# Moving each sub-layer's pre-norm, sub-tile by sub-tile, beside the output projection ahead of it

## The chip, the cores and the metric

The kernel runs on the 8 cores of one Trainium2 chip, all with the same program. The metric is the device time in microseconds of the slowest core; lower is better. Each core takes one of the 8 prompt sequences and 16 of the 128 sample sequences.

## What is computed

One layer of a hybrid decoder, for 2048 prompt rows and 64 sample rows per core, width 1024. Each of three sub-layers has a norm ahead of it and a norm behind it:

```python
def rmsnorm(x, w):
    y = xf * lax.rsqrt(jnp.mean(xf * xf, axis=-1, keepdims=True) + EPS)
    return (y * w.astype(jnp.float32)).astype(x.dtype)

def layer(x, ...):
    x = x + 0.5 * rmsnorm(swiglu(rmsnorm(x, n_ffn1_pre), wg, wu, wd), n_ffn1_post)
    mix, new = mixer(rmsnorm(x, n_mix_pre), ...)
    x = x + rmsnorm(mix, n_mix_post)
    x = x + 0.5 * rmsnorm(swiglu(rmsnorm(x, n_ffn2_pre), ...), n_ffn2_post)
```

`swiglu` is `(silu(x @ wg) * (x @ wu)) @ wd` with an inner width of 2816. The mixer projects its input, runs a recurrent branch (RG-LRU) and a state-space branch (SSD) over the sequence, merges them under two gates and ends in an output projection 1024 by 1024.

## The kernel before, in words

The prompt is cut into 4 tiles of 512 rows; the sample rows are a fifth, small tile behind them. The loop over tiles (L840) loads `X` (4 sub-tiles of 128 rows, one 2 MB transfer on the queue of POOL), calls `ffn` (L391), `mixer` (L433), `ffn`, and stores `X` to `yp`, again on POOL's queue.

Every sub-layer begins with `rmsnorm_T` (L360): for each sub-tile ScalarE squares the rows and sums (L363), one square root (L365) and one reciprocal (L366) serve all four, and then for each sub-tile VectorE multiplies by the factor and the weight into `xnb` (L369), TensorE transposes it in eight blocks (L374), and ScalarE copies the bank into `XNT` (L375), from which all matmuls of the sub-layer read. There is one `xnb` buffer.

Every sub-layer ends in a loop over the four sub-tiles: TensorE writes the output projection of a sub-tile into two PSUM banks `p0` and `p1` (an FFN has 44 matmuls per sub-tile, L428; the mixer has 16, L806), and `post_norm_res` (L378) squares both banks on ScalarE (L379, L380), forms the factor (L381 to L383), multiplies on VectorE (L385) and adds into `X` (L388).

Between sub-layers of the prompt there are three kinds of boundary, named here A (first FFN to mixer, 4 times), B (mixer to second FFN, 4 times) and C (second FFN to the next tile's first FFN, 3 times).

Each engine takes its instructions in the order in which the Python code issues them. Waits are set by a small recorder (`Eng.op`, L90): a buffer (`Buf`) remembers who wrote and read it last, and `X` is one such buffer. Two weight buffers `nw` take turns for the norm weights, which POOL loads (L357). Matmul weights go through a ring of four slots (`wnext`, L310): in the first tile POOL loads and casts them and SP stores a copy to scratch, in later tiles SP loads the copy. `wd_load` (L329) does so for the FFN's down-projection. Scratch buffers in the arena are laid out anew at each sub-layer's start and wait for all that was issued before (`snapshot`, L141).

Of the kernel before, what the change touches and what calls it, by code (L numbers as in the profile page):

```python
# [203 lines left out]
def build(nc, NPT=4, DO_SAMPLE=True, DEBUG=False):  # L204
# [149 lines left out]
    def load_nw(idx):  # L354
# [3 lines left out]
        return nw  # L358

    def rmsnorm_T(Pt, NS, nidx):  # L360
        nw = load_nw(nidx)
        for s in range(NS):
            A(lambda h: h.activation(out=JUNK.t[0:Pt, :], in_=X.t[0:Pt, s, :], func=AF.Square, accum_out=SS.t[0:Pt, s:s + 1]),  # L363
              [X.b], [JUNK.b, SS.b])
        A(lambda h: h.activation(out=RS.t[0:Pt, 0:NS], in_=SS.t[0:Pt, 0:NS], func=AF.Sqrt, scale=1.0 / D, bias=EPS), [SS.b], [RS.b])  # L365
        V(lambda h: h.reciprocal(out=RS.t[0:Pt, 0:NS], in_=RS.t[0:Pt, 0:NS]), [RS.b], [RS.b])  # L366
        for s in range(NS):
            xb = XNB[0]
            V(lambda h: h.scalar_tensor_tensor(out=xb.t[0:Pt, :], in0=X.t[0:Pt, s, :], scalar=RS.t[0:Pt, s:s + 1], in1=nw.t[0:Pt, :],  # L369
                                               op0=ALU.mult, op1=ALU.mult), [X.b, RS.b, nw.b], [xb.b])  # L370
            bk = K.bank()
            psb = bk.t[:].bitcast(BF16)
            for c in range(8):
                TR(psb[:, c * 128:c * 128 + Pt], xb.t[0:Pt, c * 128:(c + 1) * 128], IDB.t[0:Pt, 0:Pt], [xb.b, IDB.b], bk, inc=(c == 7))  # L374
            A(lambda h: h.activation(out=XNT.t[:, :, s * 128:s * 128 + Pt], in_=psb.rearrange("p (c t) -> p c t", c=8)[:, :, 0:Pt], func=AF.Copy),  # L375
              [bk.b], [XNT.b])
# [609 lines left out]
```

How the kernel before makes its waits and increments, by code:

```python
    def need(self, sid, val):  # L59
        if val <= 0:
            return
        if self.is_pe and sid == self.sid:
            return
        if self.seen.get(sid, 0) >= val:
            return
        self.h.wait_ge(self.K.sems[sid], val)
        self.seen[sid] = val
# [22 lines left out]
    def op(self, fn, reads=(), writes=(), inc=True):  # L90
        self._deps(reads, writes)
        ins = fn(self.h)
        if inc:
            self.cnt += 1
            ins.then_inc(self.sem, 1)
            tok = (self.sid, self.cnt)
        else:
            tok = (self.sid, self.cnt + 1)
        self._upd(tok, reads, writes)
        self.K.nins += 1
        return ins
# [1 line left out]
    def dma(self, out, in_, reads=(), writes=(), add=False):  # L103
        self._deps(reads, writes)
        i = self.di % len(self.dsems)
        self.di += 1
        self.need(self.dsid[i], self.dcnt[i])
        ins = self.h.dma_start(out=out, in_=in_)
        self.dcnt[i] += 16
        ins.then_inc(self.dsems[i], 16)
        tok = (self.dsid[i], self.dcnt[i])
        self._upd(tok, reads, writes, add=add)
        self.K.nins += 1
        return ins
```

## Time and profile before

| what | us |
|---|---|
| median of 3 runs | 4761.4 (4756.6 to 4930.7) |
| profiled execution, its own time | 4760.2 |
| its span on the slowest core (5) | 4759.1 |
| spans of the eight cores | 4739.7 to 4759.1 |
| TensorE matmuls, weight loads: busy | 2801.7 (59%), 1445.2 (30%) |
| VectorE, ScalarE, POOL: busy | 1842.8 (39%), 1467.9 (31%), 147.1 (3%) |
| mean granted TensorE clock, share of full speed | 0.778 |

The times of rows are microseconds from the start of the span. PE is TensorE, PEld its weight loads, DVE VectorE, ACT ScalarE; "L347" is the line of the kernel that issued an instruction (the helper `MM` for all matmuls, `TR`, L350, for all transposes, L108 for all transfers). In a timeline a row has start, duration, engine, line, operation, tiles and count, and in brackets the idle time of the engine ahead of it with what ended it. The granted clock has two levels, 1.0 (2.4 GHz) and 0.5 (1.2 GHz); a figure between is a mean over the stretch.

### The profile page before, as it was taken

To read this page: it belongs to the slowest core of one execution; us is meant where nothing else is said; L and a number is where in the kernel's file an instruction comes from. 1 tells how busy PE (TensorE), PEld (TensorE's weight loads), DVE (VectorE), ACT (ScalarE), POOL (GpSimd) and SP (SyncE) were. 2 spreads that over 40 slices of the span, in tenths; PEclk is the share of its full clock that TensorE was granted. 3 is DMA by queue.
4 is the path that set the end of the run, shared out by engine and by line. 5 is a ranking of instruction groups with operands and counts; after the bars stand their busy time and mean duration, and the time that the engine had idled before them with its cause. 6 is when DMAs were issued, how large, how long until landed. Compare 5 with 4: busy or idle time off the path is not lost.

```text
span 4759.1 us, 46363 instructions; the slowest of 8 cores (4739.7 to 4759.1 us)
## 1 busy us (share of the span) xinstructions
PE 2801.7 (59%) x13909; PEld 1445.2 (30%) x13909; DVE 1842.8 (39%) x3217; ACT 1467.9 (31%) x2942; POOL 147.1 (3%) x192
## 2 busy tenths in 40 slices
PE   4455555565665555787755547867564467533544
PEld 1122233222332233333322333333133333222433
DVE  1023765220223755322237553222365632114550
ACT  1036422120227422122275221222752212136211
POOL 1100000011000000000000000000000000000000
PEclk8777876877887876988878678888796788755656
DMA  8934800698311100243212001432120014244546
GB/s 175 182 70 92 166 1 0 97 189 201 142 71 63 67 1 0 93 168 129 77 55 81 1 0 67 170 118 111 36 102 0 1 49 164 96 173 151 163 124 211
DMA packets 200580, 458.85 MB, mean 96 GB/s; under 512 B 12834, under 2 KB 134442, under 8 KB 169517
## 3 DMA queue, kind: packets, MB, share of 16 engines
q1 hardware_dynamic: 54720, 321.00, 18.4%
q0 software_dynamic: 112592, 118.11, 14.1%
q10 hardware_dynamic: 33024, 16.78, 1.3%
q8 instruction: 117, 1.92, 0.2%
q14 instruction: 127, 1.04, 0.1%
HBM read 428.79 MB, written 91.62 MB: 109 GB/s over the span
## 4 chain that ended last, share of the span: by engine, by line
PE 43%; DVE 18%; ACT 16%; DMA 14%; issue 7%; DVEq 1%; POOL 1%; ACTq 0%; SPq 0%; POOLq 0%
PE bank L347 38%; DMA ring<-wg 5%; PE bank L350 4%; DVE arena L463 4%; DMA ring<-wscr 3%; DVE sst L691 2%; ACT junk L755 1%; ACT arena L475 1%; DVE xnb L369 1%; DVE arena L691 1%; ACT junk L363 1%; ACT L510 1%; ACT L506 1%; ACT arena L575 1%; DMA arena<-sss 1%
## 5 line engine op out<-in xcount | busy, mean ns | idle before, releaser
L347 PE MATMUL bank<-xnt,ring 128*128 128x512 bf16 (+1 forms) x6080 | 1278.1, 375 | 180.7 <-DMA ring<-wu 116.6
L347 PEld LDWEIGHTS bank<-xnt,ring 128*128 128x128 bf16 x6080 | 566.9, 109 | 846.4 <-issue 368.6
L347 PE MATMUL bank<-arena 128*128 128x512 bf16 (+5 forms) x2688 | 441.9, 311 | 149.9 <-DMA arena<-wd 48.5
L421 DVE TENSOR_TENSOR arena<-arena,bank 128x512 bf16<-128x512 f32 x182 | 124.9, 686 | 763.1 <-PE bank L347 623.5
L463 DVE SCALAR_TENSOR_TENSOR arena<-arena,pf 128x512 f32<-128x512 f32 (+1 forms) x600 | 394.8, 658 | 64.1 <-DVE arena L463 0.9
L347 PEld LDWEIGHTS bank<-arena 128*128 128x128 bf16 (+3 forms) x2688 | 230.0, 101 | 432.6 <-issue 264.6
L350 PE MATMUL bank<-idb,arena 128*128 128x128 bf16 (+2 forms) x680 | 78.5, 275 | 439.2 <-DVE arena L761 275.5
L420 ACT ACTIVATE arena<-bank 128x512 f32<-128x512 f32 x182 | 108.5, 596 | 678.2 <-PE bank L347 678.1
L347 PE MATMUL bank<-arena,const 128*128 128x512 f32 (+2 forms) x340 | 185.3, 641 | 144.7 <-DVE arena L712 106.4
L347 PE MATMUL bank<-arena,ring 128*128 128x512 bf16 (+1 forms) x960 | 203.8, 369 | 73.2 <-DMA ring<-wscr 35.9
L350 PE MATMUL bank<-idb,xnb 128*128 128x128 bf16 (+1 forms) x408 | 50.3, 302 | 309.6 <-DVE xnb L369 309.6
L347 PE MATMUL bank<-arena,rgw 128*128 128x512 bf16 (+1 forms) x80 | 33.9, 524 | 312.8 <-ACT arena L491 289.4
L350 PEld LDWEIGHTS bank<-idb,arena 128*128 128x128 bf16 (+2 forms) x680 | 61.0, 129 | 475.3 <-issue 475.3
L347 PE MATMUL bank<-ones,arena 128*128 128x1 f32 x512 | 111.3, 352 | 147.6 <-DVE arena L631 147.6
L719 ACT ACTIVATE arena<-bank 128x512 f32<-128x512 f32 (+1 forms) x136 | 79.5, 584 | 382.4 <-PE bank L347 382.4
L691 DVE SCALAR_TENSOR_TENSOR sst<-sst,arena,bank 128x128 f32<-128x128 f32 x256 | 88.8, 347 | 178.8 <-PE bank L347 150.1
L347 PEld LDWEIGHTS bank<-ones,arena 128*128 128x128 f32 x512 | 110.4, 332 | 149.2 <-issue 149.2
L347 PE MATMUL bank<-const 128*128 128x512 f32 (+1 forms) x272 | 153.7, 650 | 0.0
L475 ACT ACTIVATE arena<-bank 128x512 f32<-128x512 f32 (+1 forms) x200 | 104.5, 523 | 139.3 <-PE bank L347 128.8
L347 PEld LDWEIGHTS bank<-arena,ring 128*128 128x128 bf16 x960 | 88.8, 108 | 177.1 <-issue 98.3
L350 PEld LDWEIGHTS bank<-idb,xnb 128*128 128x128 bf16 (+1 forms) x408 | 38.5, 136 | 324.7 <-issue 324.7
L347 PE MATMUL bank<-ring,xnt 128*128 128x512 bf16 (+2 forms) x680 | 128.8, 348 | 11.5 <-ACT arena L513 9.8
(159 smaller groups left out, 3281.0 us busy)
## 6 DMA issues: line engine op xcount, KB each, us to landing
ring<-wscr SPq DMA_DIRECT2D x192, 1024.0 KB, 5.4
wscr<-ring SPq DMA_DIRECT2D x48, 1024.0 KB, 7.5
arena<-wdscr SPq DMA_DIRECT2D x88, 512.0 KB, 6.4
arena<-sss POOLq DMA_DIRECT2D x16, 1024.0 KB, 9.5
o_sss<-arena ACTq DMA_DIRECT2D x16, 1024.0 KB, 6.5
nw<-nv POOLq DMA_DIRECT2D x30, 512.0 KB, 5.8
ring<-win POOLq DMA_DIRECT2D x12, 1024.0 KB, 9.9
ring<-wg POOLq DMA_DIRECT2D x22, 512.0 KB, 15.2
```

The source lines that it names most:

```text
L347: return pe.op(lambda h: h.matmul(out, lhsT, rhs, start=start, stop=stop), reads, [bk.b], inc=stop)
L350: return pe.op(lambda h: h.transpose(out, in_, ident), reads, [bk.b], inc=inc)
L363: A(lambda h: h.activation(out=JUNK.t[0:Pt, :], in_=X.t[0:Pt, s, :], func=AF.Square, accum_out=SS.t[0:Pt, s:s + 1]), [X.b], [JUNK.b, SS.b])
L369: V(lambda h: h.scalar_tensor_tensor(out=xb.t[0:Pt, :], in0=X.t[0:Pt, s, :], scalar=RS.t[0:Pt, s:s + 1], in1=nw.t[0:Pt, :], op0=ALU.mult, ...
L420: A(lambda h: h.activation(out=sg.t[:, 0:W_], in_=pg.t[:, 0:W_], func=AF.Silu), [pg.b], [sg.b])
L421: V(lambda h: h.tensor_tensor(out=HT.t[:, fc0:fc0 + nb, :].rearrange("p a b -> p (a b)"), in0=sg.t[:, 0:W_], in1=pu.t[:, 0:W_], op=ALU.mul ...
L463: V(lambda h: h.scalar_tensor_tensor(out=XC.t[:, 0:T_], in0=wk.t[:, k * sh:k * sh + T_], scalar=PF.t[:, base_w + cidx * 4 + k:base_w + cid ...
L475: A(lambda h: h.activation(out=wk.t[:, 3 * sh:3 * sh + T_], in_=bk.t[:, 0:T_], func=AF.Copy), [bk.b], [wk.b])
L506: A(lambda h: h.activation(out=t_sa.t[:, 0:T_], in_=pa.t[:, 0:T_], func=AF.Sigmoid, bias=PF.t[:, PF_BA + c:PF_BA + c + 1]), [pa.b, PF.b], ...
L510: A(lambda h: h.activation(out=t_a.t[:, 0:T_], in_=t_sa.t[:, 0:T_], func=AF.Exp, scale=NSP8.t[:, c:c + 1]), [t_sa.b, NSP8.b], [t_a.b])
L691: V(lambda h: h.scalar_tensor_tensor(out=Sn.t[:, hc, :], in0=Sb.t[:, hc, :], scalar=CD.t[:, hc * nseq + b:hc * nseq + b + 1], in1=bk.t[:, ...
L719: A(lambda h: h.activation(out=LT.t[0:Pq, :, :].rearrange("p a b -> p (a b)"), in_=bks.t[0:Pq, 0:4 * Pq], func=AF.Exp), [bks.b], [LT.b])
```

## The change

`rmsnorm_T` is split into `rms_part`, the whole pre-norm of one sub-tile, with its own small buffers per sub-tile, its own square root and reciprocal, and two `xnb` buffers. `X` is tracked as four buffers `XB`. `ffn` and `mixer` get a callback `after_sub`: behind the output-projection matmuls of sub-tile s they issue the callback for sub-tile s-1 and only then the post-norm of s; the callback for the last sub-tile comes at the end. For a prompt tile `aft1` and `aft2` issue the pre-norm of the mixer and of the second FFN. `aft3` stores the sub-tile to `yp` on ScalarE's queue, loads the next tile's sub-tile into the same place on POOL's queue, and issues the next tile's first pre-norm for it. The sample tile keeps the order it had. In the mixer the buffer `t_a` becomes the same as `t_sa`.

```diff
-    XNB = [K.sb("xnb0", [128, D], BF16)]
+    XB = [Buf("xb%d" % i) for i in range(4)]
+    SSs = [K.sb("ss_%d" % i, [128, 1], F32) for i in range(4)]
+    RSs = [K.sb("rs_%d" % i, [128, 1], F32) for i in range(4)]
+    XNB = [K.sb("xnb%d" % i, [128, D], BF16) for i in range(2)]
...
+    def rms_part(Pt, s, nw):
+        ss, rs = SSs[s], RSs[s]
+        A(lambda h: h.activation(out=JUNK.t[0:Pt, :], in_=X.t[0:Pt, s, :], func=AF.Square, accum_out=ss.t[0:Pt, 0:1]),
+          [XB[s]], [JUNK.b, ss.b])
+        A(lambda h: h.activation(out=rs.t[0:Pt, 0:1], in_=ss.t[0:Pt, 0:1], func=AF.Sqrt, scale=1.0 / D, bias=EPS), [ss.b], [rs.b])
+        V(lambda h: h.reciprocal(out=rs.t[0:Pt, 0:1], in_=rs.t[0:Pt, 0:1]), [rs.b], [rs.b])
+        xb = XNB[s % 2]
+        V(lambda h: h.scalar_tensor_tensor(out=xb.t[0:Pt, :], in0=X.t[0:Pt, s, :], scalar=rs.t[0:Pt, 0:1], in1=nw.t[0:Pt, :],
+                                           op0=ALU.mult, op1=ALU.mult), [XB[s], rs.b, nw.b], [xb.b])
+        bk = K.bank()
+        psb = bk.t[:].bitcast(BF16)
+        for c in range(8):
+            TR(psb[:, c * 128:c * 128 + Pt], xb.t[0:Pt, c * 128:(c + 1) * 128], IDB.t[0:Pt, 0:Pt], [xb.b, IDB.b], bk, inc=(c == 7))
+        A(lambda h: h.activation(out=XNT.t[:, :, s * 128:s * 128 + Pt], in_=psb.rearrange("p (c t) -> p c t", c=8)[:, :, 0:Pt], func=AF.Copy),
+          [bk.b], [XNT.b])
...
-        rmsnorm_T(Pt, NS, npre)
+        if not pre_done:
+            rmsnorm_T(Pt, NS, npre)
...
+            if after_sub is not None and s >= 1:
+                after_sub(s - 1)
             post_norm_res(Pt, s, p0, p1, nwp, YT, 0.5)
+        if after_sub is not None:
+            after_sub(NS - 1)
...
-            t_sa, t_sx, t_a, t_mu, t_h, t_gg = R_["sa"], R_["sx"], R_["a"], R_["mu"], R_["h"], R_["gg"]
+            t_sa, t_sx, t_mu, t_h, t_gg = R_["sa"], R_["sx"], R_["mu"], R_["h"], R_["gg"]
+            t_a = t_sa
...
-        io.dma(X.t[:, :, :], xp[t0:t0 + 512, :].rearrange("(s p) d -> p s d", p=128), writes=[X.b])
-        ffn(0, 512, 128, 4, 0, 1)
-        mixer(512, 128, 4, 1, ti == 0, PC)
-        ffn(1, 512, 128, 4, 4, 5)
-        io.dma(yp[t0:t0 + 512, :].rearrange("(s p) d -> p s d", p=128), X.t[:, :, :], reads=[X.b])
+        if ti == 0:
+            for s_ in range(4):
+                io.dma(X.t[:, s_, :], xrows(xp, t0, s_), writes=[XB[s_]])
...
+        def aft1(s_):
+            if nw_mix[0] is None:
+                nw_mix[0] = load_nw(2)
+            rms_part(128, s_, nw_mix[0])
...
+        def aft3(s_, t0=t0, last=(ti + 1 == NPT)):
+            act.dma(xrows(yp, t0, s_), X.t[:, s_, :], reads=[XB[s_]])
+            if not last:
+                if nw_nx[0] is None:
+                    nw_nx[0] = load_nw(0)
+                io.dma(X.t[:, s_, :], xrows(xp, t0 + 512, s_), writes=[XB[s_]])
+                rms_part(128, s_, nw_nx[0])
+
+        ffn(0, 512, 128, 4, 0, 1, pre_done=(ti > 0), after_sub=aft1)
+        mixer(512, 128, 4, 1, ti == 0, PC, pre_done=True, after_sub=aft2)
+        ffn(1, 512, 128, 4, 4, 5, pre_done=True, after_sub=aft3)
```

On ScalarE, at the end of tile 0's first FFN, the order before is this (`junk` takes the squares that are only summed; L379, L380 and L382 are a post-norm, L363, L365 and L375 the pre-norm of the mixer):

```order
L379 ACTIVATE junk,ss_24<-bank 128x512
L380 ACTIVATE junk,ss_24<-bank 128x512
L382 ACTIVATE rs_25<-ss_24 128x1
L379 ACTIVATE junk,ss_24<-bank 128x512
L380 ACTIVATE junk,ss_24<-bank 128x512
L382 ACTIVATE rs_25<-ss_24 128x1
L363 ACTIVATE junk,ss<-x 128x1024 x4
L365 ACTIVATE rs<-ss 128x4
L375 ACTIVATE xnt<-bank 128x8x128 x4
```

And this is the changed order there (L385, L386 and L388 are now the post-norm; L365, L367 and L376 the pre-norm of one sub-tile):

```order
L385 ACTIVATE junk,ss_33<-bank 128x512
L386 ACTIVATE junk,ss_33<-bank 128x512
L388 ACTIVATE rs_34<-ss_33 128x1
L365 ACTIVATE junk,ss_11<-x 128x1024
L367 ACTIVATE rs_15<-ss_11 128x1
L376 ACTIVATE xnt<-bank 128x8x128
L385 ACTIVATE junk,ss_33<-bank 128x512
L386 ACTIVATE junk,ss_33<-bank 128x512
L388 ACTIVATE rs_34<-ss_33 128x1
```

The copy into `XNT` of a sub-tile has moved from behind all post-norms to between its own post-norm and the next one.

At the end of tile 0's second FFN the order before on ScalarE reads as the first one above. In the changed kernel a store stands in each round there as well:

```order
L388 ACTIVATE rs_34<-ss_33 128x1
L108 DMA yp<-x 128x1024
L365 ACTIVATE junk,ss_11<-x 128x1024
L367 ACTIVATE rs_15<-ss_11 128x1
L376 ACTIVATE xnt<-bank 128x8x128
L385 ACTIVATE junk,ss_33<-bank 128x512
L386 ACTIVATE junk,ss_33<-bank 128x512
```

The store has moved here from POOL's queue, and the square behind it reads the next tile's rows.

On POOL's queue, from the last weight load of tile 0 to the loads of tile 1's norm weights (`nw_8` and `nw_9` are the two weight buffers), with what left marked - and what came marked +:

```order
 L108 DMA arena<-wd 128x2x1024 x4
-L108 DMA yp<-x 128x4x1024
-L108 DMA x<-xp 128x4x1024
+L108 DMA nw_8<-nv 128x1024
+L108 DMA x<-xp 128x1024 x4
```

One load of 2 MB behind one store of 2 MB has become four of 512 KB, and each of them waits for its own store on the other queue.

## Rows read from the trace of the kernel before

**Rows 1.** The page's chain that ended last: shares by engine.

```profile
PE 43%; DVE 18%; ACT 16%; DMA 14%; issue 7%; DVEq 1%; POOL 1%; ACTq 0%; SPq 0%; POOLq 0%
```

**Rows 2.** Table of waits: who <- releaser; us in total, times, longest.

```profile
PE bank L350 <- DVE xnb L369: 309.6, 51, 35.9
```

**Rows 3.** Timeline of TensorE around the first A, tile 0.

```profile
300.66 1.01 PE L350 MATMUL bank<-idb,xnb 128*128 128x128 bf16 x8 [12.02 <-DVE xnb L369]
303.32 1.01 PE L350 MATMUL bank<-idb,xnb 128*128 128x128 bf16 x8 [1.64 <-DVE xnb L369]
...
310.96 1.44 PE L347 MATMUL bank<-xnt,ring 128*128 128x512 bf16 x3 [1.32 <-ACT xnt L375]
```

**Rows 4.** Timeline of ScalarE around the first A, tile 0.

```profile
260.31 0.60 ACT L380 ACTIVATE junk<-bank 128x512 bf16<-128x512 f32 x1 [5.99 <-PE bank L347]
...
288.80 0.60 ACT L380 ACTIVATE junk<-bank 128x512 bf16<-128x512 f32 x1 [4.01 <-PE bank L347]
...
293.50 1.06 ACT L363 ACTIVATE junk<-x 128x1024 bf16<-128x1024 f32 x1 [3.46 <-DVE x L388]
...
298.46 0.21 ACT L365 ACTIVATE rs<-ss 128x4 f32<-128x4 f32 x1
301.77 1.02 ACT L375 ACTIVATE xnt<-bank 128x1024 bf16<-128x1024 bf16 x1 [3.10 <-PE bank L350]
...
309.79 1.02 ACT L375 ACTIVATE xnt<-bank 128x1024 bf16<-128x1024 bf16 x1 [1.63 <-PE bank L350]
```

**Rows 5.** Timeline of VectorE around the first A, tile 0.

```profile
264.99 1.22 DVE L388 SCALAR_TENSOR_TENSOR x<-arena,x 128x1024 f32<-128x1024 f32 x1
...
292.13 1.23 DVE L388 SCALAR_TENSOR_TENSOR x<-arena,x 128x1024 f32<-128x1024 f32 x1
```

**Rows 6.** Stretch: busy us (instructions) of five engines, PEclk, DMA, GB/s.

```profile
300.00:311.00 11.00, 4.08 (x33) 3.16 (x34) 4.26 (x4) 4.10 (x4) 0.88 (x1) 0.50 0.65 132
```

**Rows 7.** Timeline of ScalarE around B, tile 1.

```profile
2020.23 0.60 ACT L380 ACTIVATE junk<-bank 128x512 bf16<-128x512 f32 x1 [1.09 <-PE bank L347]
...
2022.84 0.60 ACT L379 ACTIVATE junk<-bank 128x512 bf16<-128x512 f32 x1
...
2023.68 0.60 ACT L380 ACTIVATE junk<-bank 128x512 bf16<-128x512 f32 x1
...
2037.24 1.06 ACT L363 ACTIVATE junk<-x 128x1024 bf16<-128x1024 f32 x1 [3.46 <-DVE x L388]
```

**Rows 8.** Timeline of TensorE around B, tile 1.

```profile
2054.69 1.86 PE L347 MATMUL bank<-xnt,ring 128*128 128x512 bf16 x4 [1.32 <-ACT xnt L375]
```

**Rows 9.** Timeline of ScalarE around C, tile 1 to 2.

```profile
2144.18 0.60 ACT L380 ACTIVATE junk<-bank 128x512 bf16<-128x512 f32 x1 [4.12 <-PE bank L347]
```

**Rows 10.** Timeline of TensorE around C, tile 1 to 2.

```profile
2211.87 3.57 PE L347 MATMUL bank<-xnt,ring 128*128 128x512 bf16 x8 [1.32 <-ACT xnt L375]
```

**Rows 11.** Transfers: queue, operation, count, KB each, median us from issue to landing.

```profile
x<-xp POOLq DMA_DIRECT2D x4, 2048.0 KB, 8.4
...
yp<-x POOLq DMA_DIRECT2D x4, 2048.0 KB, 7.5
...
x<-xs POOLq DMA_DIRECT2D x4, 64.0 KB, 2.4
ys<-x POOLq DMA_DIRECT2D x4, 64.0 KB, 2.2
```

**Rows 12.** Timeline of POOL's queue around B, tile 0.

```profile
999.05 0.54 POOL L108 DMA_DIRECT2D nw<-nv  x1 [1.73 <-DVE arena L385]
...
1027.19 0.90 POOL L108 DMA_DIRECT2D ring<-wg  x1 [3.13 <-PE bank L347]
```

**Rows 13.** Timeline of TensorE in tile 0's second FFN.

```profile
1066.01 8.81 PE L347 MATMUL bank<-xnt,ring 128*128 128x512 bf16 x32 [11.04 <-DMA ring<-wu]
```

**Rows 14.** The chain that ended last, in order of time, behind tile 3.

```profile
4107.79 1.24 DVE x L388
...
4109.61 7.76 DMA yp<-x
```

More of the change, by code:

```diff
@@ L362, in rmsnorm_T @@
         for s in range(NS):
[L363 to L376, printed above, removed]
+            rms_part(Pt, s, nw)
     def post_norm_res(Pt, s, p0, p1, nw, YT, scale):
@@ L388, in post_norm_res, with ffn @@
         V(lambda h: h.scalar_tensor_tensor(out=X.t[0:Pt, s, :], in0=YT.t[0:Pt, :], scalar=scale, in1=X.t[0:Pt, s, :],
-                                           op0=ALU.mult, op1=ALU.add), [YT.b, X.b], [X.b])
-    def ffn(fi, T_, Pt, NS, npre, npost):
+                                           op0=ALU.mult, op1=ALU.add), [YT.b, XB[s]], [XB[s]])
+    def ffn(fi, T_, Pt, NS, npre, npost, pre_done=False, after_sub=None):
         AR.reset()
@@ L430, in ffn, with mixer @@
                        fc == 0, fc == NFC - 1, [HT.b, WDp[fc // 2].b], ph)
+            if after_sub is not None and s >= 1:
+                after_sub(s - 1)
             post_norm_res(Pt, s, p0, p1, nwp, YT, 0.5)
-    def mixer(T_, Pt, NS, nseq, first, cst):
+        if after_sub is not None:
+            after_sub(NS - 1)
+    def mixer(T_, Pt, NS, nseq, first, cst, pre_done=False, after_sub=None):
         sh = nseq
@@ L448, in mixer @@
         XCBs = [AR.alloc("xcb%d" % i, [128, T_], BF16) for i in range(2)]
-        RT = [{n: AR.alloc("t_%s%d" % (n, i), [128, T_], F32) for n in ("sa", "sx", "a", "mu", "h", "gg")} for i in range(2)]
-        rmsnorm_T(Pt, NS, 2)
+        RT = [{n: AR.alloc("t_%s%d" % (n, i), [128, T_], F32) for n in ("sa", "sx", "mu", "h", "gg")} for i in range(2)]
+        if not pre_done:
+            rmsnorm_T(Pt, NS, 2)
         nwp = load_nw(3)
@@ L808, in mixer @@
                     MM(ph.t[0:Pt, :], MT.t[:, k, s * 128:s * 128 + Pt], ws.t[:, k * 512:(k + 1) * 512], k == 0, k == 7, [MT.b, ws.b], ph)
+            if after_sub is not None and s >= 1:
+                after_sub(s - 1)
             post_norm_res(Pt, s, p0, p1, nwp, YT, 1.0)
+        if after_sub is not None:
+            after_sub(NS - 1)
     def fm_to_rows(src_fn, nchunks, ncols, STw, store_fn):
@@ L838, in build, with xrows, aft2 @@
           None)
+    def xrows(d, t0, s_):
+        return d[t0 + s_ * 128:t0 + (s_ + 1) * 128, :]
     for ti in range(NPT):
         t0 = ti * 512
-        io.dma(X.t[:, :, :], xp[t0:t0 + 512, :].rearrange("(s p) d -> p s d", p=128), writes=[X.b])
-        ffn(0, 512, 128, 4, 0, 1)
-        mixer(512, 128, 4, 1, ti == 0, PC)
-        ffn(1, 512, 128, 4, 4, 5)
-        io.dma(yp[t0:t0 + 512, :].rearrange("(s p) d -> p s d", p=128), X.t[:, :, :], reads=[X.b])
+        if ti == 0:
+            for s_ in range(4):
+                io.dma(X.t[:, s_, :], xrows(xp, t0, s_), writes=[XB[s_]])
+        nw_mix = [None]
+        nw_f2 = [None]
+        nw_nx = [None]
+        def aft1(s_):
+            if nw_mix[0] is None:
+                nw_mix[0] = load_nw(2)
+            rms_part(128, s_, nw_mix[0])
+        def aft2(s_):
+            if nw_f2[0] is None:
+                nw_f2[0] = load_nw(4)
+            rms_part(128, s_, nw_f2[0])
+        def aft3(s_, t0=t0, last=(ti + 1 == NPT)):
[8 more added lines that the diff above has]
+        ffn(1, 512, 128, 4, 4, 5, pre_done=True, after_sub=aft3)
     W0, W1, W2 = alloc_stg()
@@ L859, in build @@
         for t in range(4):
-            io.dma(X.t[t * 16:(t + 1) * 16, 0, :], xs[:, t, :], writes=[X.b], add=(t > 0))
+            io.dma(X.t[t * 16:(t + 1) * 16, 0, :], xs[:, t, :], writes=[XB[0]], add=(t > 0))
         def rows_to_fm(load_fn, nrows, nchunks, dst, TMw):
@@ L883, in build @@
         for t in range(4):
-            io.dma(ys[:, t, :], X.t[t * 16:(t + 1) * 16, 0, :], reads=[X.b])
+            io.dma(ys[:, t, :], X.t[t * 16:(t + 1) * 16, 0, :], reads=[XB[0]])
         W0, W1, W2 = alloc_stg()
```

## The prediction, made before the run

> **What bounds the kernel now.** I read the chain of waits first. No engine holds the end: TensorE has 43% of the chain, VectorE 18%, ScalarE 16%, DMA 14% [rows 1]. So I looked at the places that the diff touches, in the timeline of each engine. In the table of waits, TensorE's transposes of the normalised rows waited 309.6 us for VectorE's `xnb` over 51 pre-norm sub-tiles [rows 2]. That is the pool the change draws on.
>
> At each boundary A, B and C I measure from z, the moment at which ScalarE starts the second square (L380) of sub-tile 0's post-norm, which is when sub-tile 0's last matmul is done, up to the next sub-layer's first matmul:
>
> - A: 260.31 to 310.96, so 50.6 us [rows 3, 4].
> - B: 2020.23 to 2054.69, so 34.5 us [rows 7, 8].
> - C: 2144.18 to 2211.87, so 67.7 us [rows 9, 10].
>
> The stretch holds the same work at all three: three more sub-tiles of matmuls, four post-norms, four pre-norms, and at C also a store and a load of 2 MB. It lasts differently because the three remaining matmul groups take about 9.5 us each in an FFN (the squares of the last and first sub-tile, 288.80 and 260.31 [rows 4], lie 28.5 us apart) and by their count (16 matmuls against 44) only about 3.5 us each in the mixer's output projection.
>
> **The steps of one sub-tile, from the rows.** A post-norm that has both banks waiting takes 0.84 us from its first to its second square (2022.84 to 2023.68 [rows 7]) and 4.56 us from there to the new X (288.80 to 292.13+1.23 [rows 4, 5]): 5.4 us. Sub-tile 0's is 5.9 us from z (260.31 to 264.99+1.22 [rows 4, 5]), since it also loads ScalarE's function table. A pre-norm of one sub-tile takes 0.14 us to its square, 1.24 us for the square (four stand from 293.50 to 298.46 [rows 4]), and 2.20 us over square root, reciprocal and multiply to the first transpose (298.46 [rows 4] to 300.66 [rows 3]): 3.6 us. From the transposes to the copy into `XNT` it is 1.11 us (to 301.77), and from the last copy to the first matmul 1.17 us (309.79 to 310.96 [rows 3, 4]). Those transposes ran at a granted clock of 0.50, that is 1.2 GHz [rows 6]; at the upper level I put 0.7 us for the 1.11. The copy holds ScalarE for 1.02 us [rows 4], and 1.1 us with its wait.
>
> **The change, part by part.** It takes the four pre-norms out of the end of the stretch and puts that of sub-tile s-1 behind the matmuls of sub-tile s and ahead of the post-norm of s. It adds little: three more square roots and reciprocals of one column per boundary, which the 2.20 us above hold. What it changes is the order. On ScalarE, in order, now stand post-norm s-1, then square, square root and `XNT` copy of pre-norm s-1, then post-norm s. The copy waits for the transposes, these for VectorE's multiply, that for the square root, and that for the post-norm's X. So the whole sub-tile is one loop of waits: 5.4 + 3.6 + 1.11 + 1.1 = 11.2 us (10.8 at the full clock), and the next post-norm can't start inside it, although its matmuls are long done. Before, the post-norms of different sub-tiles overlapped, and so did square, multiply and transposes of different pre-norms.
>
> The new stretch from z: the first transposes are ready after 5.9 + 3.6 = 9.5 us, three loops follow, and 1.11 + 1.17 = 2.3 us bring the next matmul.
>
> - A: 9.5 + 3 × 10.8 + 2.3 = 44.2 us against 50.6. One matmul group (9.5 us) and its transposes (0.7 us) fit into a loop, so the matmuls hide. Saving 6.4 us, times 4: **-25.6 us**. What remains exposed is the last loop.
> - B: 9.5 + 3 × 11.2 + 2.3 = 45.4 us against 34.5, since only 3.5 us of matmuls lie in a loop: a loss of 10.9 us. For tiles 1 to 3: **+32.7 us**.
> - B in tile 0 costs more. There the second FFN waits for weights that POOL fetches one after another (for instance 11.04 us at 1066.01 [rows 13]). POOL's load of the post-norm weight waits for the last post-norm's multiplies and stands ahead of the weight blocks (999.05, then 1027.19 after only 3.13 us of waiting for TensorE [rows 12]). The last X was done at 16.9 us after z (0.14 us before 2037.24 [rows 7]); now at 9.5 + 33.6 - 3.6 = 39.5 us. The stream starts 22.6 us later, less the 3.13 us of slack: **+19.5 us**.
> - C: each sub-tile now adds its own round trip between new X and square: a store on ScalarE's queue, then a load on POOL's that waits for the store's landing, and ScalarE waits in line for the load. The trace has no 512 KB store or load of X. 64 KB took 2.2 us (`ys`) and 2.4 us (`xs`), 2 MB 7.5 us (`yp`) and 8.4 us (`x`) [rows 11]. Between these by size, 512 KB gives 3.4 and 3.8 us; with about 0.6 us from X to a store's issue, as at the last tile (4107.79+1.24 to 4109.61 [rows 14]), and 0.2 us to hand over, I take 8.0 us. Then 9.5 + 8.0 + 3 × 19.2 + 2.3 = 77.4 us against 67.7: 9.7 us, times 3: **+29.1 us**. The bounds: at the 64 KB prices the round trip is 5.4 us and C 67.0 us (-2 us in all); at the 2 MB prices it is 16.7 us and C 112 us (+133 us). I stay near the low end because little else moves in these gaps. The matmuls may drop to 1.2 GHz in the waits: 44 of them at the 0.45 us of the eight after such a gap (3.57 us [rows 10]) are 19.6 us against 18.1 us of room, so at worst 1.5 us stick out at each of two groups, 9 us in all, in the range only.
> - The end of the last tile: four small stores replace the 2 MB one, for which the staging buffers wait 7.76 us [rows 14]; 3.4 us do now: **-4.4 us**.
> - The start: X comes as four loads, so the weights issue up to three issue slots later and the first pre-norm starts earlier. Bounds -5 and +2 us; the first FFN waits for weights anyway, so I take 0.
> - The `sa`/`a` buffer sharing: ScalarE's sigmoid now waits where the exponential did, behind a copy that already waits for a later scan. 0.
>
> - Other queues: the pre-norm's weight load is issued a few sub-tiles earlier on POOL, into a buffer that is long free: 0. The next sub-layer's arena buffers now wait for the last pre-norm too, so SP's first `wd` load starts some 6 us later against the matmuls; the weight block behind it on SP waits for the first matmul group of the FFN in any case, and the load is needed only by the down-projection: 0, and at most the 6 us per FFN if this cover were gone. The second `XNB` buffer: 0, since the copy on ScalarE already keeps the loops apart.
>
> Here the Trainium skill speaks against the change: its page "DMA: Bandwidth & Descriptors", in "Anatomy of one DMA — SWDGE (gpsimd) path", gives every transfer about 2.0 us plus its bytes at 436 GB/s, and its rules for kernel authors ask for one large transfer. An estimate from that page is 3.2 us for 512 KB, so C would lose about 0.8 us less per loop and the sum would be some 10 us lower. The 64 KB rows agree with it (2.2 us), the 2 MB row of 7.5 us lies above its 6.8 us.
>
> The sum: -25.6 + 32.7 + 19.5 + 29.1 - 4.4 = +51 us. The profiled execution took 4760.2 us, 1.2 us below the median shown of 4761.4, so the two can stand for each other: **4811 us**.
>
> **The rivals.**
>
> 1. *It hides as meant.* Every boundary leaves only the last sub-tile's pre-norm open. A and B then save three squares and three transposing steps, 3 × 1.24 + 3 × 2.66 = 11.7 us each (303.32 less 300.66 is the 2.66 [rows 3]), and C also three of four round trips, some 21 us: 8 × 11.7 + 3 × 21 = 157 us, 4761 - 157 - 4 = 4600 us. For it: ScalarE and VectorE are mostly idle in these stretches. Against it: the copy stands ahead of the next post-norm in one queue, and the waits are real. The page "Perfetto Trace Analysis" of the Trainium skill calls ScalarE's and VectorE's queues strict first-in-first-out (section "Tensor Engine Instruction (MATMUL, LD_WEIGHTS)"), by which this rival falls.
> 2. *The round trip decides, and the kernel is slower by over 2%.* A store of 512 KB to 6.5 us and a load to 6 us, with 0.8 us between: 13.3 us, so C loses 9.7 + 4 × 5.3 = 31 us, times 3 = 93 us, and the total is 4875 us. It decides from a round trip of about 12 us on. For it: the 8 us is a line between two sizes, and the queue on POOL is new for this. Against it: 2 MB takes only 7.5 us.
> 3. *No net change.* The round trip is the 5.4 us of small transfers and tile 0's weight stream catches up the delay beyond 10.9 us: -25.6 + 43.6 - 2 - 4.4 = +12 us, 4772 us.
>
> **How the numbers follow.** Forecast 0.77, rival 1 0.05, rival 2 0.08, rival 3 0.10. The range 4774 to 4856 takes the forecast with C's round trip between 6 and 11 us and the most of rival 3. A change of under 2% (95 us, about what a measurement of this kernel can tell from no change) holds the forecast and rival 3, and the fringes of the others: faster 0.04, within 0.88, slower 0.08.
>
> **What the new profile would show.** From z to the next matmul about 44 us at A, 45 at B, 77 at C. On ScalarE, each post-norm's first square would start right behind an `XNT` copy, not at its matmuls' end. TensorE would wait 6 to 8 us for `xnb` between the groups at B and C, under 1 us at A. At C, ScalarE would wait for `x<-xp` four times per boundary. I am wrong if post-norm squares start while a copy of the sub-tile before is outstanding, if B got shorter, or if the round trip is far from 8 us.

## The result, and the profile after

The changed kernel took **1.0102 times** the time of the kernel before (95% interval 1.0087 to 1.0116): slower by 1.0%, some 49 us of 4760, clear of the noise but inside the 2% called "same". From the 4760.2 us of the profile that is 4809 us; its own profiled execution took 4810.1 us. The forecast was 4811. Some executions of these kernels ran with a die (four cores) at a lower granted clock: the slow ones are left out of every ratio, which left two of the experiments without one, and stretches are read from undisturbed dies alone, as is the *die span* below, the median over such dies of the median span of a die's cores.

The chain that ended last, on the page of the changed kernel, answers to [rows 1]:

```profile
PE 39%; DVE 20%; ACT 17%; DMA 14%; issue 8%; DVEq 1%; POOL 1%; ACTq 0%; POOLq 0%; SPq 0%
```

TensorE lost four points to VectorE, ScalarE and issue. The table of waits of the changed kernel (us in total, times, longest) answers to [rows 2]:

```profile
ACT xnt L376 <- PE bank L353: 163.1, 51, 14.9
ACT junk L365 <- DMA x<-xp: 137.1, 13, 10.7
...
PE bank L353 <- DVE xnb L370: 332.2, 47, 31.2
```

The pool that the change was to draw on has not shrunk: 332.2 us against 309.6. Within the stretches of tile 1 (defined below; slowest core) these waits went from 17.0 to 10.5 us at A, from 18.9 to 26.4 at B and from 34.0 to 35.6 at C.

The table gives the stretches as the prediction measured them, from z to the next sub-layer's first matmul (the median over the eight cores of the profiled executions, averaged over the tiles). "FFN2 behind B" runs from tile 0's next matmul to the following z, "end" from tile 3's z to its following matmul.

| stretch, us | before | predicted | after | times | predicted sum | measured sum |
|---|---|---|---|---|---|---|
| A | 50.7 | 44.2 | 43.1 | 4 | -25.6 | -30.6 |
| B, tile 0 | 35.3 | 45.4 | 57.2 | 1 | | +22.0 |
| FFN2 behind B, tile 0 | 167.3 | 175.9 | 175.2 | 1 | +19.5 with the row above | +7.9 |
| B, tiles 1 to 3 | 34.6 | 45.4 | 44.3 | 3 | +32.7 | +29.0 |
| C | 68.1 | 77.4 | 72.9 | 3 | +29.1 | +14.2 |
| end | 91.6 | 87.2 | 86.3 | 1 | -4.4 | -5.3 |
| sum | | | | | +51 | +37 |

(Measured sums add each tile's own difference. The 175.9 is 167.3 + 8.6, the 19.5 less the 10.9 of the stretch. The end's 87.2 is 91.6 - 4.4.) The median core's span grew by 40 us, from 4750.4 to 4790.4. What is left of the 40 is the sum of some 9 us more in the four mixers between A and B and 4 us less in the sample tile; the mixers' lengths go up and down by 2 to 7 us from kernel to kernel without a pattern, so it is not assigned.

**A**, ScalarE's timeline of the changed kernel in tile 0 (core 7, as below; answers to [rows 4]):

```profile
261.21 0.60 ACT L386 ACTIVATE junk<-bank 128x512 bf16<-128x512 f32 x1 [6.46 <-PE bank L350]
...
271.41 1.02 ACT L376 ACTIVATE xnt<-bank 128x1024 bf16<-128x1024 bf16 x1 [2.69 <-PE bank L353]
272.33 0.59 ACT L385 ACTIVATE junk<-bank 128x512 bf16<-128x512 f32 x1
```

And TensorE's (answers to [rows 3]):

```profile
270.70 0.61 PE L353 MATMUL bank<-idb,xnb 128*128 128x128 bf16 x8
271.15 9.66 PE L350 MATMUL bank<-arena 128*128 128x512 bf16 x44
281.06 0.61 PE L353 MATMUL bank<-idb,xnb 128*128 128x128 bf16 x8 [0.25 <-DVE xnb L370]
...
302.00 1.01 PE L353 MATMUL bank<-idb,xnb 128*128 128x128 bf16 x8 [9.86 <-DVE xnb L370]
304.28 3.57 PE L350 MATMUL bank<-xnt,ring 128*128 128x512 bf16 x8 [1.27 <-ACT xnt L376]
```

From z to the first transposes 9.5 us, loops of 10.4 and 10.5 us, 2.3 us behind the last: the steps of the prediction. A group of 44 matmuls fills a loop; only the last loop (9.86) stands open.

**B, tile 1**, ScalarE (answers to [rows 7]):

```profile
2051.45 0.60 ACT L386 ACTIVATE junk<-bank 128x512 bf16<-128x512 f32 x1 [2.20 <-PE bank L350]
...
2061.87 1.02 ACT L376 ACTIVATE xnt<-bank 128x1024 bf16<-128x1024 bf16 x1 [2.98 <-PE bank L353]
2062.79 0.59 ACT L385 ACTIVATE junk<-bank 128x512 bf16<-128x512 f32 x1
...
2072.74 1.02 ACT L376 ACTIVATE xnt<-bank 128x1024 bf16<-128x1024 bf16 x1 [3.02 <-PE bank L353]
```

And TensorE (answers to [rows 8]):

```profile
2060.76 1.01 PE L353 MATMUL bank<-idb,xnb 128*128 128x128 bf16 x8 [6.00 <-DVE xnb L370]
2061.56 4.94 PE L350 MATMUL bank<-ring,arena 128*128 128x512 bf16 x16
2071.63 1.01 PE L353 MATMUL bank<-idb,xnb 128*128 128x128 bf16 x8 [5.12 <-DVE xnb L370]
...
2093.36 1.01 PE L353 MATMUL bank<-idb,xnb 128*128 128x128 bf16 x8 [9.86 <-DVE xnb L370]
2095.63 4.74 PE L350 MATMUL bank<-xnt,ring 128*128 128x512 bf16 x15 [1.27 <-ACT xnt L376]
```

Each post-norm's first square (L385) starts right behind the copy (L376) of the sub-tile before. The matmuls it needs were done before TensorE began its 6.00 us wait, at 2054.76; it started 8.0 us later. The loop is 10.9 us.

**C, tile 1 to 2**, ScalarE (answers to [rows 9]):

```profile
2184.41 0.60 ACT L386 ACTIVATE junk<-bank 128x512 bf16<-128x512 f32 x1 [4.39 <-PE bank L350]
...
2190.40 0.34 ACTq L108 DMA_DIRECT2D yp<-x  x1
2197.52 1.06 ACT L365 ACTIVATE junk<-x 128x1024 bf16<-128x1024 f32 x1 [10.58 <-DMA x<-xp]
...
2202.05 1.02 ACT L376 ACTIVATE xnt<-bank 128x1024 bf16<-128x1024 bf16 x1 [3.09 <-PE bank L353]
...
2208.38 0.34 ACTq L108 DMA_DIRECT2D yp<-x  x1
2215.56 1.06 ACT L365 ACTIVATE junk<-x 128x1024 bf16<-128x1024 f32 x1 [10.56 <-DMA x<-xp]
...
2219.91 1.02 ACT L376 ACTIVATE xnt<-bank 128x1024 bf16<-128x1024 bf16 x1 [2.91 <-PE bank L353]
```

TensorE's first transposes there, and POOL's second load:

```profile
2200.94 1.01 PE L353 MATMUL bank<-idb,xnb 128*128 128x128 bf16 x8 [7.47 <-DVE xnb L370]
```

```profile
2211.58 0.53 POOL L108 DMA_DIRECT2D x<-xp  x1 [17.40 <-DMA yp<-x]
```

And its transfers on the page (KB each, median us to landing; answer to [rows 11]):

```profile
x<-xp POOLq DMA_DIRECT2D x16, 512.0 KB, 3.8
...
yp<-x ACTq DMA_DIRECT2D x16, 512.0 KB, 2.7
```

From a store's issue to the square of what its load brought are 7.1 and 7.2 us; with the 0.07 us from the new X (VectorE's add, 2207.08 + 1.23) to the second issue the round trip is 7.25 us, not 8.0. The second load is issued 3.20 us behind its store, some 0.5 us after the store's 2.7. Of the 13 waits for `x<-xp` above, twelve are these, four at each of the three C.

**B, tile 0**, POOL's queue (answers to [rows 12]) and then VectorE, both of the changed kernel:

```profile
990.23 0.87 POOL L108 DMA_DIRECT2D ring<-wu  x1 [9.19 <-DMA ring<-wg]
991.09 0.56 POOL L108 DMA_DIRECT2D nw<-nv  x1
1027.06 0.54 POOL L108 DMA_DIRECT2D nw<-nv  x1 [35.41 <-DVE arena L391]
```

```profile
985.05 0.16 DVE L368 RECIPROCAL rs<-rs 128x1 f32<-128x1 f32 x1 [1.70 <-ACT rs L367]
997.29 1.28 DVE L370 SCALAR_TENSOR_TENSOR xnb<-x,rs,nw 128x1024 bf16<-128x1024 f32 x1 [12.07 <-DMA nw<-nv]
```

The factor of sub-tile 0 is there at 985.2; the multiply waits 12.07 us for the pre-norm's weight, whose load stood behind a `wu` block that waited 9.19 us for the block before it. The load was issued at 991.09, 5.9 us after the factor was there, and the multiply started 6.2 us behind that issue, so the load's own time is about half of the wait. The prediction had priced this load at 0. The second `nw` row is the post-norm's weight, which holds the weight stream for 35 us as foreseen.

The end, the chain of waits behind tile 3 (answers to [rows 14]):

```profile
4167.50 1.24 DVE x L394
4168.80 2.65 DMA yp<-x
```

### The profile page after: what moved, and what is told of

It is laid out like the page before. It is cut to its first block, busy times and chain, and to the rows that moved or that the text cites. A ratio compares the mean times of both kernels' runs of the same rounds, so it can differ in the third digit from the quotient of the medians.

```text
span 4808.7 us, 46530 instructions; the slowest of 8 cores (4783.2 to 4808.7 us)
## 1 busy us (share of the span) xinstructions
PE 2821.5 (59%) x13909; PEld 1444.7 (30%) x13909; DVE 1849.1 (38%) x3253; ACT 1474.6 (31%) x2978; POOL 149.6 (3%) x200
## 4 chain that ended last, share of the span: by engine, by line
PE 39%; DVE 20%; ACT 17%; DMA 14%; issue 8%; DVEq 1%; POOL 1%; ACTq 0%; POOLq 0%; SPq 0%
PE bank L350 34%; DMA ring<-wg 6%; PE bank L353 4%; DVE arena L475 4%; DMA ring<-wscr 2%; DVE sst L704 2%; DVE arena L704 1%; ACT junk L768 1%; DVE arena L391 1%; ACT arena L487 1%; DVE xnb L370 1%; DVE x L394 1%; ACT arena L588 1%; ACT arena L732 1%; ACT L523 1%
## 5 line engine op out<-in xcount | busy, mean ns | idle before, releaser
L350 PE MATMUL bank<-arena 128*128 128x512 bf16 (+5 forms) x2688 | 454.9, 315 | 149.0 <-DMA arena<-wd 45.8
L353 PE MATMUL bank<-idb,xnb 128*128 128x128 bf16 (+1 forms) x408 | 45.0, 279 | 332.8 <-DVE xnb L370 332.2
L350 PE MATMUL bank<-arena,rgw 128*128 128x512 bf16 (+1 forms) x80 | 33.7, 521 | 312.5 <-ACT arena L503 285.2
```

The source lines that it names most:

```text
L350: return pe.op(lambda h: h.matmul(out, lhsT, rhs, start=start, stop=stop), reads, [bk.b], inc=stop)
```

## The experiments

None of these kernels leaves work out. Stretches in us, as in the table above (cores 4 to 7 of b_only, 0 to 3 of nw_early, else the median of all); the last column is the die span, in us less that of the kernel before, run beside it (for "after", the two dies of the profiled execution before):

| kernel | A | B, tile 0 | FFN2 behind | B, 1 to 3 | C | ratio to before, 95% | die span |
|---|---|---|---|---|---|---|---|
| before | 50.7 | 35.3 | 167.3 | 34.6 | 68.1 | 1 | 0 |
| after | 43.1 | 57.2 | 175.2 | 44.3 | 72.9 | 1.0102 (1.0087 to 1.0116) | +41 |
| a_only | 43.4 | 35.2 | 168.1 | 31.1 | 68.1 | 0.9931 (0.9892 to 0.9971) | -36 |
| b_only | 47.1 | 58.4 | 175.6 | 44.3 | 68.0 | 1.0133 (1.0072 to 1.0193) | +50 |
| c_only | 47.1 | 33.7 | 168.2 | 30.9 | 72.6 | 0.9948 (0.9909 to 0.9986) | -13 |
| xb_only | 47.2 | 35.2 | 170.8 | 30.9 | 68.0 | 0.9982 (0.9926 to 1.0038) | -21 |
| copy_late | 40.0 | 47.3 | 178.6 | 33.0 | 62.6 | 0.9908 (0.9882 to 0.9934) | -42 |
| nw_early | 43.0 | 43.9 | 175.5 | 44.4 | 73.0 | none | +28 |
| nw_both | 43.1 | 43.7 | 166.1 | 44.0 | 73.2 | none | +16 |
| undo_small | 43.6 | 58.2 | 177.9 | 44.7 | 72.9 | 1.0088 (1.0061 to 1.0115) | +45 |
| best | 40.0 | 29.5 | 178.1 | 29.5 | 32.3 | 0.9669 (0.9647 to 0.9690) | -156 |

**One boundary at a time.** Three kernels overlap A alone, B alone or C alone; the other boundaries keep the old `rmsnorm_T`. `X` stays tracked as four buffers in all three. The edit to the changed kernel for A, where the old body of `rmsnorm_T` is put back as well:

```diff
-        ffn(0, 512, 128, 4, 0, 1, pre_done=(ti > 0), after_sub=aft1)
-        mixer(512, 128, 4, 1, ti == 0, PC, pre_done=True, after_sub=aft2)
-        ffn(1, 512, 128, 4, 4, 5, pre_done=True, after_sub=aft3)
+        ffn(0, 512, 128, 4, 0, 1, pre_done=False, after_sub=aft1)
+        mixer(512, 128, 4, 1, ti == 0, PC, pre_done=True)
+        ffn(1, 512, 128, 4, 4, 5, pre_done=False)
```

For B only the mixer keeps `after_sub`, for C only the second FFN. In a_only and b_only `X` is loaded and stored again as one 2 MB transfer each, on POOL's queue.

> Only boundary A (first FFN to mixer) is overlapped; B and C keep the order of before. Theory (a boundary gains or loses by its own loop of waits, and the three add up): the stretch at A is 43 us against 50.7, 4 times 7.6 = 30 us less in all, about 4730 us. Rival (what A gives is handed back inside the mixer, whose recurrent branch waits for VectorE, or lost to the shared sa/a buffer): A is 43 us but the mixer behind it grows by as much, 4755 to 4765 us.

> Only boundary B (mixer to second FFN) is overlapped. Theory: the stretch at B is 44 us against 34.5 in tiles 1 to 3 (+29 us), and tile 0 loses about 30 us, 22 in the stretch (12 of them a wait for the norm weight) and 8 in the FFN behind it: about 4819 us. Rival (the loss of tile 0 comes from the other boundaries' transfers, not from B): tile 0 loses only the 10 us that the others lose, about 4799 us.

> Only boundary C (second FFN to the next tile's first FFN, with the four stores and loads) is overlapped. Theory: the stretch at C is 73 us against 68, three times 5 = 15 us more, and the end of the last tile 5 us less: about 4770 us. Rival (the four small transfers cost nothing because the matmuls beside them hide them, and what C lost is only a wait that A and B hand on): C is 68 us or less, 4755 us or under.

Measured: A alone gains 0.7%, B alone costs 1.3%, as expected in sign and size. The mixers behind A grew by about 2 us in all, so a_only's rival fell; and tile 0 loses as much in b_only (58.4 and 175.6) as in the changed kernel, so that loss is B's own. C alone came out 0.5% faster, where some 10 us of loss were expected. Its C stretches lost 4.5 us each, as in the changed kernel; but A in all tiles and B in tiles 1 to 3, whose order this kernel does not touch, got 3.6 us shorter. Something was in the change that the prediction had not priced, and that a changed order hides. It also says why the three single gains and losses (-33, +63 and -25 us by their ratios) don't add up to the +49 of the change: each holds this gain at boundaries where the full change has no such gain to show, some 11 us of it in a_only, 14 in b_only and 25 in c_only.

**The tracking of X alone.** The kernel before with `X` tracked as four buffers, and nothing else (the same kernel was measured twice):

```diff
+    XB = [Buf("xb%d" % i) for i in range(4)]
...
-              [X.b], [JUNK.b, SS.b])
+              [XB[s]], [JUNK.b, SS.b])
...
-                                           op0=ALU.mult, op1=ALU.add), [YT.b, X.b], [X.b])
+                                           op0=ALU.mult, op1=ALU.add), [YT.b, XB[s]], [XB[s]])
```

> The kernel before with only the tracking of X as four buffers; order, transfers and all else as before. The three kernels that overlap one boundary showed A at 47.1 us and B at 30.9 where they kept the old order. Theory (the first three squares of a pre-norm no longer wait for the last sub-tile's X, three times 1.24 us): A 47.1, B 30.9, C unchanged at 68 us, 8 times about 3.5 us, about 4733 us. Rival (those stretches shrank by the other edits, the second xnb buffer or the shared sa/a buffer): all stretches as before, 4760 us.

> The kernel before with only X tracked as four buffers, once more and with more rounds, since its first interval held both. Theory: seven stretches 3.6 us shorter, 25 us in all, about 4735 us. Rival (the shorter stretches are handed back by later waits): 4745 us or more.

ScalarE's timeline of xb_only at A, tile 0 (core 5; L364 is the pre-norm's square):

```profile
290.89 0.20 ACT L383 ACTIVATE rs<-ss 128x1 f32<-128x1 f32 x1 [0.36 <-DVE ss L382]
291.00 1.04 ACT L364 ACTIVATE junk<-x 128x1024 bf16<-128x1024 f32 x1
...
294.71 1.06 ACT L364 ACTIVATE junk<-x 128x1024 bf16<-128x1024 f32 x1
```

The first three squares no longer wait for the last sub-tile's X; in [rows 4] all four waited 3.46 us for the last writer of the single buffer `X` and began at 293.50. Three squares of 1.24 us are the 3.6 us found at A and B. In tile 0's B nothing is gained, since the pre-norm's weight arrives late there, as VectorE's timeline shows (core 5):

```profile
1007.64 1.28 DVE L370 SCALAR_TENSOR_TENSOR xnb<-x,rs,nw 128x1024 bf16<-128x1024 f32 x1 [4.20 <-DMA nw<-nv]
```

In the total the ratios did not separate it from no change, twice: 0.9982, and 0.9970 (0.9929 to 1.0012) on the repeat. The seven stretches promise 25 us, that is 0.9947, which lies in both intervals. The die spans do separate it: 21 us shorter (8 dies against 15), and 17 on the repeat (15 against 23), where the dies of one kernel scatter by 4 to 6 us (standard deviation). So most of the 25 us stays: the rival that they are handed back fell for all but a few of them.

So the overlapped order is worse than the net number says. Against B with four buffers (30.9 us) it costs 13.4 us, not 9.7; against A (47.2) it gains 4.1, not 7.6.

**The place of the copy.** Is it the `XNT` copy ahead of the next post-norm that makes the loop, or the chain through VectorE itself? Here `rms_part` returns the copy as a function `fin`, which is called behind the next post-norm, at all three boundaries; all else is the changed kernel. The mixer's part:

```diff
-            if after_sub is not None and s >= 1:
-                after_sub(s - 1)
+            fin = after_sub(s - 1) if after_sub is not None and s >= 1 else None
             post_norm_res(Pt, s, p0, p1, nwp, YT, 1.0)
+            if fin is not None:
+                fin()
```

> The changed kernel with one reordering: the copy into XNT of sub-tile s-1 is issued behind the post-norm of sub-tile s, and not ahead of it, at all three boundaries. Theory (the copy's place in ScalarE's queue closes the loop of 10.9 us): the next post-norm starts 0.1 us behind the pre-norm's square root, the loop falls to about 7.3 us, and the stretches to about 41 us at A (43 before the edit), 34 at B (44; tile 0 47 against 57) and 62 at C (73): about -8 -41 -33, so 4726 us. Rival (the loop is bound by the work itself on VectorE and ScalarE, not by the order): B stays at 42 us or more and the total above 4795 us.

ScalarE's timeline of copy_late at B, tile 1 (core 5):

```profile
2038.54 0.20 ACT L367 ACTIVATE rs<-ss 128x1 f32<-128x1 f32 x1
2038.90 0.60 ACT L385 ACTIVATE junk<-bank 128x512 bf16<-128x512 f32 x1 [0.16 <-issue]
...
2048.45 1.02 ACT L376 ACTIVATE xnt<-bank 128x1024 bf16<-128x1024 bf16 x1 [0.59 <-PE bank L353]
...
2055.37 1.02 ACT L376 ACTIVATE xnt<-bank 128x1024 bf16<-128x1024 bf16 x1 [0.59 <-PE bank L353]
```

The post-norm's square starts 0.16 us behind the pre-norm's square root, and the loop is 6.9 us instead of 10.9. A, B and C fell by 3, 11 and 10 us, and the median core's span from 4790.4 to 4709.3 us (by die spans against the kernel before, from +41 to -42): one instruction's place in one queue was worth some 80 us, and decided whether the overlap wins (0.9908) or loses (1.0102).

**The two norm weights in tile 0.** First the mixer loads the second FFN's pre-norm weight at its own start:

```diff
         nwp = load_nw(3)
+        nwn = load_nw(4) if after_sub is not None else None
```

> The changed kernel with one edit: the second FFN's pre-norm weight is loaded at the mixer's start and not at the first sub-tile of its output projection. Theory (in tile 0 VectorE waits 12 us for that weight, because POOL's queue stands before it in the weight stream): the stretch at B in tile 0 falls from 57 to 44 or 45 us and the total by about 12 us, to 4797 us. Rival (the weight stream behind it decides tile 0's second FFN anyway): the stretch is 45 us, but the FFN behind it grows by about as much, total within 3 us of 4809 us.

POOL's queue of nw_early (core 3):

```profile
988.25 0.87 POOL L108 DMA_DIRECT2D ring<-wu  x1 [9.57 <-DMA ring<-wg]
1010.97 0.55 POOL L108 DMA_DIRECT2D nw<-nv  x1 [21.85 <-DVE arena L391]
```

One `nw` load is gone from this place. B of tile 0 fell from 57.2 to 43.9 us: the 13 us that the prediction had missed. The FFN behind it stayed at 175.5, since the post-norm's weight still holds the stream (21.85). Then that load is issued behind the weight blocks as well:

```diff
-        nwp = load_nw(npost)
         FB = 1 if T_ >= 512 else 512 // T_
...
+        nwp = load_nw(npost)
         for s in range(NS):
```

> The kernel with the early pre-norm weight and one more edit: an FFN's post-norm weight is loaded behind its weight blocks and no longer ahead of them. Theory (in tile 0 POOL stood 22 us at that load, waiting for the mixer's last post-norm, with the weight stream behind it): the stretch at B in tile 0 stays 44 us, the FFN behind it, up to the second z, falls from 175.5 to 167 or 170 us, as before the change, and the total by about 6 to 8 us. Rival (the transfers as such are the limit, and starting them earlier only moves the wait into the stream): the FFN stays at 175 us and the total within 2 us.

POOL's queue of nw_both (core 3):

```profile
987.47 0.87 POOL L108 DMA_DIRECT2D ring<-wu  x1 [8.91 <-DMA ring<-wg]
999.66 0.88 POOL L108 DMA_DIRECT2D ring<-wg  x1 [11.32 <-PE bank L350]
```

The stream now waits for its slot only, and the FFN took 166.1 us, 9.4 less: the term that the prediction had named, there 8.6 us. Neither kernel has a ratio, but their die spans, 28 and 16 us above the kernel before against the changed kernel's 41, show 13 and 12 us less for the two loads.

**The small parts.** One `xnb` buffer and a buffer of its own for `a`, in the changed kernel:

```diff
-    XNB = [K.sb("xnb%d" % i, [128, D], BF16) for i in range(2)]
+    XNB = [K.sb("xnb%d" % i, [128, D], BF16) for i in range(1)]
...
-            t_a = t_sa
+            t_a = R_["a"]
```

> The changed kernel with one xnb buffer and with a buffer of its own for a. Theory (the copy on ScalarE keeps the loops apart, and the sigmoid waits for nothing new): every stretch within 0.3 us of the changed kernel and the mixer's length within its spread, 4809 us. Rival (the shared buffer slows the mixer): each mixer some 2 to 7 us shorter, 4780 to 4800 us.

Measured 1.0088 (1.0061 to 1.0115), whose interval overlaps that of the changed kernel; A, B of tiles 1 to 3 and C changed by 0.5 us or less, A and B by a little more than the 0.3 us expected. Together the two parts are worth a few us at most here.

**A version that beats both.** At B all four post-norms come in a pipelined order with the pre-norms (post-norm s, transposes and copy of s-2, square and multiply of s-1); at A the copy is late; the weights of the norms are loaded early; and at C the next tile's rows are loaded a second time, during the FFN, into scratch of their own (`XN`), so that their pre-norm waits for neither store nor reload (2 MB more per tile is read).

```diff
+            if nxt is not None and j == 8:
+                for s in range(4):
+                    act.dma(XN.t[:, s, :], xp[nxt + s * 128:nxt + (s + 1) * 128, :], writes=[XNb[s]])
...
+        for s in range(NS + 2):
+            if s < NS:
+                post_norm_res(Pt, s, pp[s][0], pp[s][1], nwp, YT, 1.0)
+            if nwn is not None and 2 <= s and s - 2 < NS - 1:
+                rms_t(Pt, s - 2)()
+            if nwn is not None and 1 <= s <= NS:
+                rms_a(Pt, s - 1, nwn)
```

> A version that takes the waits out of the loop: at A the copy stands behind the next post-norm; at B all four matmul groups are issued first and each pre-norm's multiply one sub-tile, its transposes two sub-tiles behind the post-norm; at C the next tile's rows are loaded a second time, early, into a scratch buffer that the FFN leaves free, so that the next pre-norm waits for neither store nor load; the norm weights are loaded ahead. Theory: stretches of 41 us at A, 26 to 28 at B, 33 at C, against 50.7, 34.5 and 68 in the kernel before: -38 -28 -105 -5 us, about 4585 us. Rival (the waits come back as others: the extra 2 MB loads and the earlier start meet the weight stream and the FFN waits for weights): the stretches shrink as said but the FFN behind C grows, total 4650 us or more.

TensorE's timeline of best at C, tile 1 to 2 (core 7):

```profile
2122.57 0.61 PE L353 MATMUL bank<-idb,xnb 128*128 128x128 bf16 x8 [0.75 <-DVE xnb L372]
2123.01 9.66 PE L350 MATMUL bank<-arena 128*128 128x512 bf16 x44
...
2144.36 0.61 PE L353 MATMUL bank<-idb,xnb 128*128 128x128 bf16 x8 [0.78 <-DVE xnb L372]
2146.23 13.97 PE L350 MATMUL bank<-xnt,ring 128*128 128x512 bf16 x64 [1.27 <-ACT xnt L381]
```

The pre-norms at C hide: waits of 0.8 us, and the next sub-layer starts 1.9 us behind the last transposes. C fell from 68.1 to 32.3 us, B to 29.5, A to 40.0, and the kernel took 0.9669 of the time before, some 4603 us. That is 18 us above the 4585 expected. The stretches shrank by the 176 us expected, but tile 0's second FFN is 11 us longer than in the kernel before (178.1 for 167.3; it waits for weights, once for 13.58 us, and counted from B's z it ends no earlier, after 207.6 us for 202.6), and the mixers are some 7 us longer. Some 2 us per boundary of C's gain are only moved: here z itself comes late, since the copy of a pre-norm stands ahead of the post-norm's squares, and the second FFNs of tiles 1 and 2 are longer by that. ScalarE, same place (sub-tile 0's matmuls end at 2111.71):

```profile
2112.42 1.02 ACT L381 ACTIVATE xnt<-bank 128x1024 bf16<-128x1024 bf16 x1 [9.74 <-PE bank L353]
2113.34 0.59 ACT L391 ACTIVATE junk<-bank 128x512 bf16<-128x512 f32 x1
```

## Why the prediction was right, and where it was off

The sign, the mechanism and the total were right, the total by some luck. One term was 15 us too high, another 10 too low, and the measured terms add up to +37 us, not +51. The 49 us of the ratio are reached only with what the prediction had no term for: 3 us in the mixers and the sample tile, and 9 because the slowest core lies 18 us above the median core in the profiled execution after the change, and 9 before it. That spread is not explained here. None of the prediction's signs of being wrong came, but TensorE's waits between the groups were 5.1 to 6.0 us at B and 4.9 to 7.5 at C (tile 1), where it had said 6 to 8.

- *The loop of waits* held as put: 9.5 us to the first transposes, 2.3 us behind the last, loops of 10.4 us at A (10.8 predicted) and 10.9 at B (11.2). Hence A -30.6 for -25.6 and B +29.0 for +32.7: the steps laid end to end made a loop 0.3 to 0.4 us too dear. That the copy is what closes the loop is shown by copy_late.
- *Rival 1*, that it hides as meant, fell for the reason given: one queue in order. The Trainium skill's page "Perfetto Trace Analysis", section "Tensor Engine Instruction (MATMUL, LD_WEIGHTS)", calls ScalarE's and VectorE's queues strict first-in-first-out; the 8.0 us that a ready post-norm stood behind the copy agree with it. The order alone does not bring what the rival promised: copy_late saves 44 us of its 161, of which A has nearly all that the rival gave it (10.7 us for 11.7). That best with 4603 us lies at the rival's 4600 is chance, since it gets there by another way: C -36 us for the rival's -21, by reading the rows twice, and B -5 for -12.
- *C* was the term mis-sized most: +14.2 for +29.1. The first transposes came 16.5 us after z (2184.41 to 2200.94) instead of 17.5, and the loop took 17.9 us (copies at 2202.05 and 2219.91) instead of 19.2; the round trip of 7.25 us for 8.0 is some 3 of the 4.5 us per boundary. Two parts of it were too dear, the store (2.7 us, where the line between 64 KB and 2 MB had given 3.4) and the way from X to the store's issue (0.07 for 0.6); the hand-overs were too cheap, 0.7 us for 0.2; the load's 3.8 was met. The 3.2 us estimated in the prediction by the Trainium skill's page "DMA: Bandwidth & Descriptors", section "Anatomy of one DMA — SWDGE (gpsimd) path", is the page's fit for transfers that POOL issues: the load on POOL's queue took 0.6 us more, and to the store, which ScalarE issues, the section does not apply. Rival 2 needed 12 us and was far off; rival 3 needed 5.4 us and a weight stream that catches up, and tile 0's second FFN got 7.9 us longer.
- *B in tile 0* failed at one step, "the pre-norm's weight load is issued a few sub-tiles earlier on POOL, into a buffer that is long free: 0". The buffer was free, the queue was not: the load stood behind a weight block that itself waited for a transfer, and its own 6 us came on top. The cost was 13 us (nw_early). The trace of the kernel before had it already, in two rows of POOL's queue that the prediction left aside:

```profile
995.90 0.88 POOL L108 DMA_DIRECT2D ring<-wu  x1 [8.91 <-DMA ring<-wg]
996.76 0.56 POOL L108 DMA_DIRECT2D nw<-nv  x1
```

  There the multiply came late enough for this load to be in time. The other half, the delayed stream, was priced at 8.6 us and measured 7.9 (9.4 in nw_both). So +29.9 for +19.5.
- *The end*: -5.3 for -4.4; a store of 512 KB landed in 2.65 us there, not 3.4.
- *Buffers priced at 0* (`xnb`, `a`) were within 0.5 us per boundary in undo_small. The start and SP's `wd` load were not tried apart, but the traces bear out their 0: the first z came at 257.5 us for 257.3 (median core), and the second FFNs of tiles 1 to 3, from their first matmul to the next z, are together 1 us longer.
- *What the sum did not see* is the tracking of `X`. It changed nothing in the forecast of the new order, as that was built from z with no such wait; but it made the change look 3.6 us per boundary better at A and B than the order deserves.

## What to carry to other kernels

When two chains are interleaved on one in-order queue, put the last step of the older chain, the one that waits for other engines, behind the first steps of the next chain; ahead of them it turned two overlapping chains into one loop here, as long as the sum of its steps (10.9 us for 6.9). Before an instruction that moves is priced at nothing, look at what stands ahead of it in its queue, not only at whether its buffer is free. And run the bookkeeping part of a change (finer tracking, more buffers) by itself, since it can bring a gain that the costly part then gets the credit for.

## What the runs showed of the hardware

A 512 KB store on ScalarE's queue landed in 2.7 us, only 0.5 us more than the 64 KB store's 2.2 on POOL's queue [rows 11], while the load of the same size on POOL's queue took 3.8. Size was not what set the difference between the two, and whether it is the queue or the direction was not tried by itself. Best has 512 KB loads on ScalarE's queue, and they took 4.1 us at least, over all cores, and 7.2 in the median; but they are issued four at a time beside the weight stream, so they do not settle it.
